# Prompt attention: who copies the carried row out of PSUM, ScalarE or VectorE

**Profiler page.** The page is one execution under the profiler, slowest core; times in us unless marked ns, Lnnn a source line. Parts: engine busy times, 40 slices in busy tenths (PEclk is TensorE's granted clock), DMA queues, the critical chain, the costliest instruction groups (busy, mean ns, idle before and its releaser), DMA issues. The chain is left out here.

```text
span 1830.4 us, 27703 instructions
## 1 busy us (share of the span) xinstructions
PE 1668.0 (91%) x10864; PEld 1456.9 (80%) x10864; DVE 735.2 (40%) x1252; ACT 604.1 (33%) x1138; POOL 434.3 (24%) x306
## 2 busy tenths in 40 slices
PE   4999995999979898777399899999999999999997
PEld 2899993777744444356389799999999999999997
DVE  3501002444467877546603643232323332323225
ACT  3511102233358886435235431212121212111123
POOL 0122103222200000100145442323233332323230
PEclk8899997999989999577689999999999999999999
DMA  9133117666320000933252211111111011111102
GB/s 328 47 108 120 64 36 235 207 210 184 115 105 24 24 1 1 309 122 103 79 200 89 91 64 47 46 46 46 46 40 47 28 46 46 46 46 46 47 12 98
DMA packets 116177, 164.54 MB, mean 90 GB/s; under 512 B 6970, under 2 KB 80141, under 8 KB 116086
## 3 DMA queue, kind: packets, MB, share of 16 engines
q1 hardware_dynamic: 110864, 146.49, 24.6%
q0 software_dynamic: 5120, 16.78, 3.0%
q10 hardware_dynamic: 102, 0.03, 0.0%
HBM read 141.98 MB, written 21.30 MB: 89 GB/s over the span
## 5 line engine op out<-in xcount | busy, mean ns | idle before, releaser
L468 PE MATMUL psum<-op_hi,out_hi 128*128 128x384 f32 (+1 forms) x960 | 320.8, 334 | 3.6 <-DVEq L2561 1.9
L470 PE MATMUL psum<-op_hi,out_lo 128*128 128x384 f32 (+1 forms) x960 | 314.5, 328 | 0.0
L469 PE MATMUL psum<-op_lo,out_hi 128*128 128x384 f32 (+1 forms) x960 | 314.4, 327 | 0.0
L468 PE MATMUL psum<-mlp_a_hi,out_hi 128*128 128x384 f32 (+1 forms) x768 | 251.0, 327 | 0.5 <-DVE x1T L2588 0.5
L470 PE MATMUL psum<-mlp_a_hi,out_lo 128*128 128x384 f32 (+1 forms) x768 | 250.8, 327 | 0.0
L469 PE MATMUL psum<-mlp_a_lo,out_hi 128*128 128x384 f32 (+1 forms) x768 | 250.5, 326 | 0.0
L2478 POOL TENSOR_TENSOR out_lo<-out_raw,out_hi 128x2048 fp32r<-128x2048 f32 x31 | 143.2, 4620 | 271.7 <-ACT out_hi L2501 271.7
L2574 DVE TENSOR_TENSOR mlp_sq<-mlp_relu 128x384 f32<-128x384 f32 (+1 forms) x96 | 88.3, 921 | 280.5 <-ACT mlp_relu L2516 280.5
L468 PEld LDWEIGHTS psum<-op_hi,out_hi 128*128 128x128 f32 x960 | 181.6, 189 | 7.7 <-DVEq L2561 2.7
L469 PEld LDWEIGHTS psum<-op_lo,out_hi 128*128 128x128 f32 x960 | 181.6, 189 | 2.5
L470 PEld LDWEIGHTS psum<-op_hi,out_lo 128*128 128x128 f32 x960 | 181.4, 189 | 0.0
(11 more groups left out here) (338 smaller groups left out, 2990.5 us busy)
## 6 DMA issues: line engine op xcount, KB each, us to landing
sa_k<-in_cache_k SPq DMA_DIRECT2D x64, 256.0 KB, 3.1
sa_v<-in_cache_v POOLq DMA_DIRECT2D x64, 256.0 KB, 4.0
out_raw<-in_w_up SPq DMA_DIRECT2D x16, 1024.0 KB, 5.4
out_raw<-in_w_down SPq DMA_DIRECT2D x16, 1024.0 KB, 4.9
out_raw<-in_w_out SPq DMA_DIRECT2D x12, 1024.0 KB, 4.8
ada_w<-in_w_ada SPq DMA_DIRECT2D x22, 512.0 KB, 4.9
in_raw<-in_w_in SPq DMA_DIRECT2D x8, 1024.0 KB, 6.0
ada_w<-in_w_ada SPq DMA_DIRECT2D x3, 2048.0 KB, 13.9
```

The lines of the kernel that those rows point to most:

```text
L468: pe.matmul(out, w_hi, x_hi, start=(k == 0), stop=False)
L469: pe.matmul(out, w_hi, x_lo, start=False, stop=False)
L470: return pe.matmul(out, w_lo, x_hi, start=False, stop=(k == nk - 1))
```

**Old kernel.**

- median of 3 runs: 1831.27 us (1829.87 to 1833.74)
- the profiled execution: 1832.12 us, of which 1830.4 us span
- prompt attention in the span: from 519.7 us (first scores) to 730.8 us (last output part)
- busy over the whole span: PE 91%, DVE 40%, ACT 33%, POOL 24%

**Task.**

```
z = einsum("bqhd,bkhd->bhqk", q, k) * HEAD_DIM ** -0.5 + bias
log_stay = where(causal, log_sigmoid(-z), 0)
log_after = cumsum(log_stay, axis=3, reverse=True) - log_stay
w = where(causal, exp(log_sigmoid(z) + log_after), 0)
out = einsum("bhqk,bkhd->bqhd", w, v)
```

**Patch.** ScalarE's `carry_hi` goes away. VectorE's `carry_lo` becomes `carried`, which waits for TensorE's picks, makes the high part by a copy of its own, waits for that copy, and then makes the low part as before. Place in VectorE's order, shapes, tiles and semaphores stay.

```
-                def carry_hi(u):
-                    if last(u):
-                        return
-                    m, x = carries_before(u), left(*block_of(u)[1:])
-                    act.wait_ge(s_cs, m + 1)
-                    act.copy(later[m % 2][:, x:512], C[:, x:512]).then_inc(s_eh, 1)
-
                 for s in range(TOTAL + 2):
                     if s < TOTAL:
                         absolute(s)
                     if s >= 2:
                         weights(s - 2)
-                        carry_hi(s - 2)
                     if s < TOTAL:
                         exp_and_log(s)
...
-                def carry_lo(u):
+                def carried(u):
                     if last(u):
                         return
                     m, x = carries_before(u), left(*block_of(u)[1:])
                     rows = HALF[1]
+                    dve.wait_ge(s_cs, m + 1)
+                    dve.tensor_copy(later[m % 2][:, x:512], C[:, x:512]).then_inc(s_eh, 1)
                     dve.wait_ge(s_eh, m + 1)
                     dve.tensor_tensor(later[m % 2][rows, x:512], C[rows, x:512], later[m % 2][rows, x:512],
                                       ALU.subtract).then_inc(s_e, 1)
...
                     if 0 <= s - 2 < TOTAL:
-                        carry_lo(s - 2)
+                        carried(s - 2)
```

More of the change, by code:

```diff
@@ L1395, in weights @@
                         act.activation(ring(w, NW, u, h), z(u, h), ACT.Exp).then_inc(s_w, h.stop - h.start)
[L1397 to L1402, removed]
                 for s in range(TOTAL + 2):
```

**Estimate beforehand.** Bound: a loop round several engines in prompt attention, with ScalarE's copy on its path. Delays per chunk, 0.32 + 3 x 0.96 + 4 x 0.49 = 5.2 us, added to 1831.27 gave 1836.5 us; range +3.8 to +8.7 us.

**After the run.** The edit hardly moved the run time (+0.39%).

The changed kernel took 1837.17 us (median of 9 runs) against 1828.91 us for the kernel before (9 runs, those of the first table among them): a ratio of 1.0039, 95% interval 1.0028 to 1.0049. On 1828.91 us that is 7.1 us slower, 5.1 to 9.0. The ratio isn't the quotient of these two medians, which lie 8.3 us apart; where this document speaks of a time as a whole it goes by ratios. The forecast was 5.2 us slower, with 3.8 to 8.7 as its own range. The interval takes in 5.2 and also the 7.7 that the prediction gave for copies that don't start early, so the time by itself doesn't decide between them; the rows do.

A forecast was written before the change was run, and what follows sets the result against it.

The forecast's parts named there:

- copies that don't start early: Narrow copies starting 0.03 us after the preceding VectorE instruction ends, 0.11 us more for each of 23: 7.7 us slower.
- The loop: Full-width step: copy, low part, second-half softplus, TensorE's subtraction and picks close a period of 5.19 us, 5.30 after.
- The price of the copy: VectorE's copy of the carried row from PSUM: 692 ns at 512 columns, narrower ones 0.56, 0.43 and 0.29 us.
- ScalarE's relief: Removing 40 copies from ScalarE gains nothing: in the full step it was ahead, idle 0.32 us before the copy.
- Narrow copies queue behind the softplus, and start 0.08 early: At 24 narrow carries, delay is copy - 0.08 + 0.03 - VectorE's idle time, in us.
- The seams pass the delay on: Between chunks VectorE waits 1.75 us for a logarithm; no copy stands ahead there, so delays pass in full.
- TensorE's wait for the low part of the softplus: In the stage, TensorE's wait for L1427 would be longer by as much as the chunk is.
- The sum, 5.2 us: Delays of the prompt attention stage's chunks added: 0.32 + 3 x 0.96 + 4 x 0.49 = 5.2 us slower.
- Swallowed: VectorE's idle time takes in the 24 narrow copies; only 16 x 0.106 = 1.7 us remain: 1833.0 us; chance 0.15.
- ScalarE the pacemaker: Stage paced by ScalarE, so losing its full copies gives back at most 9.4 us: 1821.9 us; chance 0.05.
- Fast copy: VectorE's full-width copy takes 427 ns, in all -2.8 us: 1828.5 us, no measurable change; chance 0.03.
- VectorE the bound: No VectorE wait shrinks, all added copies count: 21.3 us, 1852.6 us; chance 0.07, shared with anything above 8.7.

The follow-up runs named there:

- first profile: Changed kernel, unaltered, the slowest of its nine executions, set against the first profile of the kernel before: 1842.44 us.
- second profile: Changed kernel profiled again, unaltered: 1837.19 us.
- short scaling: GpSimd scales 16 instead of 1024 columns of q, in the kernel before (ratio 1.0005) and in the changed kernel (1.0026 against before).
- the two part kernels: Kernel before with VectorE copying only the 16 carries of width 512 (ratio 1.0009), or only the 24 narrow ones (1.0033).

**Why the prediction was right, and what it left out.**

- *The loop.* Right. The pieces named for the step of 5.19 us are the loop: a copy 0.106 us longer made it 5.31 (5.30 forecast), a second copy 6.02, and the carry taken out of it 4.43.
- *The price of the copy.* Right: 692, 548, 417 and 283 ns against 692, 560, 430 and 290.
- *ScalarE's relief is worth nothing.* Right. VectorE's waits for logarithms stayed, 17.3 to 18.1 us, and ScalarE's wait for TensorE (L1395 on L1332) rose from 14.6 to 29.4 us. Its idle time rose by 22.7 us in the first profile and 21.1 in the second, where the copies had been 18.8.
- *Narrow copies queue behind the softplus, and start 0.08 early.* Right: 582.33 against 582.41, and stretches of 0.46 to 0.55 us per ramp in the kernel with narrow copies alone, where nothing else stood out. The rule of the Trainium skill ("VectorE: DVE Perf Modes", "Two Vector instructions with no wait between them"), which gave 5.2 rather than 7.7, agrees with these rows.
- *The seams pass the delay on.* Right for the seam inside a pair: VectorE's wait there is 1.74 to 1.76 us before and after. Between pairs it is 1.68 to 1.70 us before; after, it is 1.34 once in each profile and 2.32 once where the clock had just fallen. The stretches, which are cut at the seams, still show the chunks' delays as forecast.
- *TensorE's wait for the low part of the softplus*, said to grow by as much as the chunk does. Too simple: it grew by 3.6 us in the first profile (18.8 to 22.4) and by 5.0 in the second, while the stage grew by 8.6 and 6.9. In the rest TensorE was busy longer (by 5.5 and 2.2 us).
- *The sum, 5.2 us.* Too small: 7.1 measured, and the stage alone is 6.86 us longer in the profile that lies at the median. The step of the working at fault is the sum itself, 0.32 + 3 x 0.96 + 4 x 0.49, which took every stretch outside the carries as unchanged. It left out that VectorE, once moved, meets GpSimd's scaling at another place (0.69 us in pair 1, in both profiles; it is gone with short scaling), and that TensorE's clock can fall in the changed kernel (0.98 us in pair 3 of the second profile; why it falls stays open). Both were within the range, but neither had a term. The range went up to 8.7 to take in the 7.7 of copies without an early start, which the rows refute; that it also held these two is luck.
- *The rivals.* Swallowed: fell with the two part kernels. ScalarE the pacemaker: fell, nothing got faster when it was relieved. Fast copy: fell, 692 ns. VectorE the bound: not in this order of work, where it still waits 0.19 us in a step; it does become the bound when the carry is moved behind the softplus.

**What to carry to other kernels.**

In a step in which several engines are 75 to 90% busy, follow the chain of releases once round until the gaps add up to the period. An instruction on that ring costs its difference in length each time, one that ran beside a neighbour's work costs its whole length when it joins that neighbour's queue, and relief for an engine off the ring gives nothing. Before choosing the engine for an instruction in the ring, ask whether what is queued behind it must be: here, moving the carried row behind the second half of the softplus gave 16 us, and the other engine for the copy gave none. Then the engine that is left as the bound decides where the copy belongs. Last, an instruction that is moved in time can meet another engine's work at a new place, so list what stands beside it before and after.

**What the runs showed of the hardware.**

A VectorE instruction of 0.69 us with two inputs in SBUF took 1.4 to 1.55 us when GpSimd's 1.05 us instruction on SBUF had started 0.03 to 0.31 us before it, and GpSimd took 1.47 us when VectorE had started 0.13 us before. A rounding copy of 512 columns took VectorE 692 ns from PSUM and 427 ns from SBUF, and ScalarE 586 ns from PSUM. TensorE's granted clock, at 1.2 GHz when the stage begins, came back to 2.4 GHz about 5.4 us after the first scores in one execution of the changed kernel and about 9.6 us after them in another. Inside the stage it fell to 1.2 GHz behind an idle time of 1.47 us in one kernel and stayed at 2.4 GHz behind one as long in another.
